# A mixture-of-experts kernel: the first overflowing expert as half a pair behind one unbroken loop, and the first gathers ahead of the shared down product

### What is the reference?

```python
def moe_ffn(h, w_router, b_router, w_gate, w_up, w_down, ws_gate, ws_up, ws_down):
    scores = sigmoid(h @ w_router)
    _, idx = top_k(scores + b_router, TOP_K)            # 6 of 64 experts per token
    sel = take_along_axis(scores, idx)
    wts = ROUTE_SCALE * sel / sum(sel)
    gate = sum(one_hot(idx, N_EXPERTS) * wts[..., None])
    hid = silu(einsum('btd,edf->btef', h, w_gate)) * einsum('btd,edf->btef', h, w_up) * gate[..., None]
    routed = einsum('btef,efd->btd', hid, w_down)
    shared = (silu(h @ ws_gate) * (h @ ws_up)) @ ws_down
    return routed + shared
```

### What was edited?

1. The pair loop is unbroken: one loop of eight iterations (LOOP) in place of two of four.
2. Behind it stands a **half pair** that takes the first entry of the overflow list, always, whether there is one or not. The entries are now (expert, offset) with offsets 64, 128 and 192. VectorE picks the entry's ranks (less the offset) and gate weights into the two columns behind the last expert, so that the gathers of the last two pairs, which before gathered nothing, gather its tokens. Gate goes to PSUM rows 64 to 127 and up to rows 0 to 63 at once; the down product puts its two column halves on the two halves of the rows of bank 6; y_hi and y_lo are 128x512. Its three weight units go through the ring.
3. Further entries are visited behind the half pair, before the last scatter, under a test on their number. Such a visit's weights go to ring slots, and it always computes both token groups. over_w is gone.
4. The first four gathers, and the list's product, stand ahead of the shared down product. The gathers use banks 0 to 3, and ScalarE instead of VectorE copies them; each pair of output blocks waits for its bank's copy.
5. VectorE makes the list ahead of hid of the shared expert; the second `places` follows hid.

```diff
@@ unit plan @@
-        n += 6 * NPAIR
+        n += 6 * NPAIR + 3
@@ TensorE, ahead of the loop @@
+                wait(pe, "sel_ready", l, 1)
+                for i in range(4):
+                    gather(0, i, 0, i)
+                wait(pe, "over_marked", l, 1)
...
                 for b in range(KB):
+                    if b % 2 == 0:
+                        wait(pe, "gather_copied", l, b // 2 + 1)
                     for f in range(2):
                         m = mm(ps[:, b // 2, (b % 2) * TT:(b % 2 + 1) * TT], w[:, f, b * P:(b + 1) * P],
...
-                wait(pe, "sel_ready", l, 1)
-                for i in range(4):
-                    gather(0, i, l * FILLS + max(i - 2, 0), (4, 5, 6, 4)[i])
-                wait(pe, "over_marked", l, 1)
@@ TensorE, behind the loop @@
+                with pe.Fori(0, LOOP, 1) as it:
+                    for p in range(PB):
+                        expert_pair(p, it)
+                left = visits_left(pe)
+                buf, last = (NPAIR // 2) % 2, UNIT_AT["experts", l] + 6 * NPAIR
+                wait(pe, "gather_copied", l, FILLS)
+                wait(pe, "slotT_ready", l, NPAIR + 1)
...
+                for b in range(KB):
+                    for i in range(2):
+                        r = 64 * (1 - i)
+                        m = mm(ps[r:r + 64, 5, 0:DE], hslots[:, buf, b, 0:SLOTS], w[i][:, b, :], start=(b == 0), stop=(b == KB - 1))
...
+                wait(pe, "y_ready", l, NPAIR + 1)
+                scatter()
+                wait(pe, "hid_ready", l, NPE)
...
+                wait(pe, "hidT_copied", l, NPE)
+                unit_full(pe, last + 2)
+                for f in range(2):
+                    for c in range(2):
+                        m = mm(ps[64 * c:64 * c + 64, 6, :], hidT[:, 0, f * SLOTS:(f + 1) * SLOTS], w[:, f, c * 512:(c + 1) * 512],
+                               start=(f == 0), stop=(f == 1))
+                used(m)
+                wait(pe, "slotT_ready", l, NPE + 1)
+                wait(pe, "y_ready", l, NPE + 1)
+                over_visits(pe, left, visit)
@@ ScalarE and VectorE, the half pair @@
+                fn(silu_g[0:SLOTS, 0:DE], ps[SLOTS:P, 5, 0:DE], ACT.Silu).then_inc(S["silu_done"][0], 1)
+                fn(y_hi[:, 0:512], B(6), ACT.Copy, scale=gslot[:, 0:1]).then_inc(S["yhi_done"][0], 1)
+                v.tensor_tensor(hid[0:SLOTS, 0:DE], ps[0:SLOTS, 5, 0:DE], silu_g[0:SLOTS, 0:DE], ALU.mult)\
+                v.scalar_tensor_tensor(y_lo[:, 0:512], B(6), gslot[:, 0:1], y_hi[:, 0:512].bitcast(F32), ALU.mult, ALU.subtract)\
@@ SP, behind the loop @@
+                wait(sp, "over_listed", l, 1)
+                x0 = sp.value_load(over_list[0:1, 0:1], min_val=0, max_val=NE - 1)
+                for i, v_ in enumerate((gate_r, up_r, down_r)):
+                    load(UNIT_AT["experts", l] + 6 * NPAIR + i, v_[l, x0])
```

More of the change, by code:

```diff
@@ new lines, in _ @@
+                with pe.Fori(0, LOOP, 1) as it:
+                    for p in range(PB):
+                        expert_pair(p, it)
[3 more added lines that the diff above has]
+                wait(pe, "slotT_ready", l, NPAIR + 1)
+                w = [slot(last + i).rearrange("p (b n) -> p b n", b=KB) for i in range(2)]
+                for i in range(2):
+                    unit_full(pe, last + i)
@@ L1122, in _ @@
                     tr(ps[:, 4, 0:VROWS], lvec_rows[:], VROWS).then_inc(S["vec_turned"][0], 1)
-                wait(pe, "y_ready", l, NPAIR + 1)
-                scatter(last=True)
+                for b in range(KB):
+                    r = 64 * (b // 4)
+                    for part in (y_hi, y_lo):
+                        m = mm(ps[:, b // 2, (b % 2) * TT:(b % 2 + 1) * TT], part[r:r + 64, (b % 4) * P:(b % 4 + 1) * P],
+                               slotT[r:r + 64, :], start=False, stop=False, skip_group_check=True)
+                    if b % 2:
+                        m.then_inc(S["sums_done"][0], 1)
             for b in range(KB):
@@ new lines, in _ @@
+                with act.Fori(0, LOOP, 1) as it:
+                    for p in range(PB):
+                        expert_pair(p, it)
+                wait(act, "over_listed", l, 1)
+                left = visits_left(act)
+                last = UNIT_AT["experts", l] + 6 * NPAIR
+                unit_done(act, last + 1)
+                fn(silu_g[0:SLOTS, 0:DE], ps[SLOTS:P, 5, 0:DE], ACT.Silu).then_inc(S["silu_done"][0], 1)
+                wait(act, "turned", l, NPE)
+                fn(hidT[:, 0, :], ps[:, 5, 0:P], ACT.Copy).then_inc(S["hidT_copied"][0], 1)
@@ L1370, in _ @@
+                unit_done(act, last + 2)
+                wait(act, "slotT_ready", l, NPE + 1)
+                fn(y_hi[:, 0:512], B(6), ACT.Copy, scale=gslot[:, 0:1]).then_inc(S["yhi_done"][0], 1)
+                over_visits(act, left, visit)
                 act.preload_act_table_set("natural_log_exp_and_others")
@@ L1676, in places @@
                         .then_inc(S["sel_ready"][0], 1)
-                for q in range(2):
-                    places(q, slice(q * GE, (q + 1) * GE), l * (NGRP + 2) + q + 1)
-                    if q == 0:
-                        wait(dve, "ssilu", l, 1)
-                        unit_done(dve, UNIT_AT["shared", l, 1])
-                        sig(v.tensor_tensor(hid[:], B(5), silu_g[:], ALU.mult), "shid")
-                v.scalar_tensor_tensor(over_gate[:], rank[:, :, 0:NE], float(SLOTS), gatew[:, :, 0:NE], ALU.is_ge, ALU.mult)
@@ L1692, in _ @@
[L1692 to L1694 removed]
+                places(0, slice(0, GE), l * (NGRP + 2) + 1)
+                wait(dve, "over_counted", l, 1)
+                flags, nth, mark = (over_s[:, i].rearrange("p (k e) -> p k e", k=NOV) for i in range(3))
@@ new lines, in _ @@
+                wait(dve, "ssilu", l, 1)
+                unit_done(dve, UNIT_AT["shared", l, 1])
+                sig(v.tensor_tensor(hid[:], B(5), silu_g[:], ALU.mult), "shid")
+                places(1, slice(GE, 2 * GE), l * (NGRP + 2) + 2)
+                wait(dve, "over_counted", l, 2)
+                link(v.tensor_copy(over_f[:].rearrange("p i k -> p (i k)"), ps[:, 7, 256:256 + 2 * OVL]))
+                v.tensor_copy(over_list[:, 0:OVL], over_f[:, 0])
+                sig(v.tensor_scalar(over_list[:, OVL:], over_s[:, 1, NOV * NE - 1:], -1.0, 0.0, ALU.add, ALU.max), "over_listed")
@@ new lines, in _ @@
+                with dve.Fori(0, LOOP, 1) as it:
+                    for p in range(PB):
+                        expert_pair(p, it)
+                left = visits_left(dve)
+                wait(dve, "silu_done", l, NPE)
+                v.tensor_tensor(hid[0:SLOTS, 0:DE], ps[0:SLOTS, 5, 0:DE], silu_g[0:SLOTS, 0:DE], ALU.mult)\
+                    .then_inc(S["hid_ready"][0], 1)
+                wait(dve, "hidT_copied", l, NPE)
+                v.tensor_scalar(slotT[:], ps[:, 5, 256:512], 0.0, None, ALU.is_gt)
```

311 lines of the change are left out of this document (169 added, 142 removed).

### What did one profiled run look like?

How to read it: one execution, slowest core, us unless ns; L and a number is a source line. 1 busy time by engine, 2 the same in 40 slices (tenths; PEclk the granted TensorE clock), 3 DMA queues, 4 the chain that set the end, 5 groups by cost and what they waited for, 6 DMA issues and landing times.

```text
span 1512.6 us, 24939 instructions
## 1 busy us (share of the span) xinstructions
PE 1436.5 (95%) x10171; PEld 997.1 (66%) x10171; DVE 401.9 (27%) x782; ACT 303.0 (20%) x567; POOL 42.9 (3%) x79
## 2 busy tenths in 40 slices
PE   5999899999999799999989999999999979999996
PEld 2666778666666466666667678766666656666664
DVE  1231433222222022222234132522222212222223
ACT  2232420111111011111134141211111111111112
POOL 2100003000000000000000100000000000000000
PEclk9999999999999899999999989999999999999999
DMA  9999035999999599999979802389999987999991
GB/s 364 389 402 332 3 112 187 388 420 422 422 420 409 208 384 415 423 421 422 416 269 324 284 28 84 111 324 418 422 422 417 422 324 299 414 422 419 422 421 73
DMA packets 104067, 501.98 MB, mean 332 GB/s; under 512 B 8780, under 2 KB 46032, under 8 KB 48720
## 3 DMA queue, kind: packets, MB, share of 16 engines
q1 hardware_dynamic: 101488, 496.38, 81.8%
q0 software_dynamic: 2528, 4.88, 1.0%
HBM read 499.49 MB, written 1.74 MB: 331 GB/s over the span
## 4 chain that ended last, share of the span: by engine, by line
PE 92%; DMA 3%; ACT 2%; DVE 1%; issue 1%; SPq 0%; POOL 0%; DVEq 0%; ACTq 0%
PE ps L1080 29%; PE ps L1107 15%; PE ps L1002 9%; PE ps L1009 8%; PE ps L714 4%; PE ps L917 4%; PE ps L594 4%; PE ps L724 3%; PE ps L604 2%; PE ps L977 2%; DMA ring<-in_w_in 1%; PE ps L1044 1%; DMA ring<-in_w_ada 1%; PE ps L1061 1%; PE ps L758 1%
## 5 line engine op out<-in xcount | busy, mean ns | idle before, releaser
L1080 PE MATMUL ps<-ring,hslots 128*64 128x256 f32 x4096 | 453.1, 379 | 8.3 <-issue 5.9
L1080 PEld LDWEIGHTS ps<-ring,hslots 128*64 128x64 f32 x4096 | 297.5, 137 | 178.7 <-issue 43.6
L1107 PE MATMUL ps<-ring,hidT 128*64 128x512 f32 x1024 | 233.8, 598 | 0.0
L1002 PE MATMUL ps<-sel,h_hi 128*128 128x256 f32 x544 | 147.8, 306 | 0.0
L1107 PEld LDWEIGHTS ps<-ring,hidT 128*64 128x64 f32 x1024 | 67.8, 136 | 118.2 <-issue 109.6
L1002 PE MATMUL ps<-sel,h_lo 128*128 128x256 f32 x544 | 135.3, 282 | 0.0
L1009 PE MATMUL ps<-slotT,y_hi 128*128 128x256 f32 x528 | 130.0, 284 | 5.1 <-DVE y_lo L1738 5.1
L1009 PE MATMUL ps<-slotT,y_lo 128*128 128x256 f32 x528 | 130.0, 284 | 0.0
L1738 DVE SCALAR_TENSOR_TENSOR y_lo<-ps,gslot,y_hi 128x1024 fp32r<-128x1024 f32 x64 | 82.2, 1284 | 176.3 <-ACT y_hi L1364 176.3
L1002 PEld LDWEIGHTS ps<-sel,h_hi 128*128 128x128 f32 x544 | 103.1, 190 | 24.7 <-issue 24.6
L1722 DVE TENSOR_TENSOR hid<-ps,silu_g 128x256 f32<-128x256 f32 x64 | 27.2, 425 | 344.8 <-ACT silu_g L1353 344.8
(11 more groups left out here) (321 smaller groups left out, 1244.8 us busy)
## 6 DMA issues: line engine op xcount, KB each, us to landing
ring<-in_moe_w_gate SPq DMA_DIRECT2D x128, 1024.0 KB, 7.8
ring<-in_moe_w_up SPq DMA_DIRECT2D x128, 1024.0 KB, 9.5
ring<-in_moe_w_down SPq DMA_DIRECT2D x128, 1024.0 KB, 11.1
ring<-in_w_ada SPq DMA_DIRECT2D x48, 1024.0 KB, 11.8
ring<-in_w_in SPq DMA_DIRECT2D x18, 1024.0 KB, 10.5
ring<-in_w_out SPq DMA_DIRECT2D x8, 1024.0 KB, 10.1
ring<-in_sh_w_gate SPq DMA_DIRECT2D x2, 1024.0 KB, 9.8
ring<-in_sh_w_up SPq DMA_DIRECT2D x2, 1024.0 KB, 11.6
```

Source lines behind the costliest of these rows:

```text
L1002: m = mm(o, part[:, g, b * P:(b + 1) * P], sel01[:, buf, g, :], start=(n == 0), stop=(n == 3))
L1080: m = mm(ps[64 * e:64 * e + 64, 5, h * DE:(h + 1) * DE], hslots[:, buf, b, at:at + SLOTS], w[:, b, :], start=(b == 0), stop=(b == KB - 1))
L1107: m = mm(ps[64 * e:64 * e + 64, 6 + c, :], hidT[:, f, 64 * e:64 * e + 64], w[:, f, c * 512:(c + 1) * 512], start=(f == 0), stop=(f == 1))
```

### How long did it take before?

| | |
|---|---|
| time, median of 3 runs | 1514.52 us (1512.78 to 1517.49) |
| profiled execution, its own time | 1514.39 us |
| its span, first to last instruction | 1512.6 us |
| TensorE busy | 1436.5 us (95%) |
| VectorE, ScalarE busy | 401.9 us (27%), 303.0 us (20%) |
| DMA moved | 501.98 MB, mean 332 GB/s |
| mean granted TensorE clock | 0.979 |

### What happened to the run time?

Run time went down by 3.2%.

The changed kernel takes 1465.28 us (median of 4, 1463.77 to 1466.86) against 1513.76 us before (median of 4 on the same chips): a ratio of 0.9675, 95% interval 0.9655 to 0.9696, 48.5 us less. Forecast were 1468 us within 1463 to 1478. A later set on another chip gave 1464.40 us (median of 6).

A forecast was written before the change was run, and what follows sets the result against it. TensorE was taken to bound the kernel (92% of the chain, no idle time inside the expert loop). 57.7 removed + 4.9 front - 8.1 - 7.8 half pairs - 0.5 clock = 46.2 us, giving 1468 us, range 1463 to 1478.

The forecast's parts named there:

- Removed: Mid-loop overflow visits, all on the path: 30.52 us in layer 0 and 27.21 in layer 1 go, 57.73 us.
- The half pair: Behind the last full pair: its uncovered chain delays the last scatter, costing 7.8 us per layer, 8.1 in layer 0.
- issue: TensorE passing the skipped visit loop before the last scatter: 0.5 us, bounds 0.1 and 2.97 us.
- register load: In front of the half pair's gate and up product: 0.2 us, at least nothing, at most some 1.5 us.
- hand-overs: Between engines in the half pair's chain: some 0.2 us after turning and 0.1 us around y_hi and y_lo.
- The front: Ahead of the pair loop: two TensorE idle pieces and one counts product go, 2.4 us per layer, 4.9 in both.
- The named cover: Ahead of the loop: gathers cover the hid product; the list, moved under the up product, is ready before needed.
- The clock: TensorE's lower clock level after idling in the new tail: 0.5 us added in all, up to 3 us per layer.
- The loads: Expert loop: loads follow TensorE's pace at 420 GB/s; gate loads keep about 7 us of cover.
- the rival: Unbroken loop: loads can't keep up without the visit's pause; at 2% less, 5 us in both layers, 1473 us; chance 0.05.
- Slower rival: Behind the half pair: a second list entry leaves a visit, some 42 us per layer, 1552 us; chance 0.03.
- The sum: Whole kernel: all gains less costs make 46.2 us, from the profiled 1514.39 us to 1468 us, 3.0% less.

The follow-up runs named there:

- Run 2: Changed kernel with only VectorE's order put back, the list made behind hid and the second places; median 1473.83 us.
- run 1: Changed kernel with the order ahead of the loop put back: shared down product first, then gathers, list late; median 1475.44 us.
- Run 7: Changed kernel without the scatter in each full pair, all loads kept; 1453.64 us, one run.
- run 6: Changed kernel with the number of further entries one too high, so each layer makes one visit behind the half pair; 1549.44 us, one run.
- run 8: Changed kernel without the full pairs' scatter and with only half of each gate matrix loaded, same number of loads; 1381.69 us, one run.
- run 4: Changed kernel with half pair but without the register load and the skipped visit loop; median 1461.91 us.

### Why was the prediction right, point by point?

**Removed.** 57.73 us forecast; the two loop stages fell by 58.25. The 0.5 us more are the first pair after the halt, 15.20 against 14.98 us each, which I had not counted.

**The half pair.** Forecast 7.8 us, in L0 8.1. The last scatter starts 10.68 us behind the last full down product in L1 against 2.6 before, 8.1 us later, and 8.3 us later in L0. By pieces: gate and up 3.45, as forecast; scatter 2.11 (1.92); transposes 0.76 (0.46); hidT 0.29 (0.39); down 1.96 (1.8); y_hi 0.70 and y_lo 0.76 (0.60 and 0.69); issue 0.53 (0.5); register load 0 (0.2). The forecast was too short by 0.3 us. Most of that are scatter, transposes and down product, each longer than its row; I read this as steps that nothing follows and that are paid with their whole length, where the rows of the loop show them overlapped. No run tests it. Against it stand 0.2 us for a register load that cost nothing and 0.2 us too much for the hand-overs.

**The front.** Forecast 2.4 us per layer, measured 2.46 between the marks, and 2.7 when it was put back alone. The named cover held: list and hid lay under the up product and the gathers. Run 2 shows that 1.4 of the 2.5 us per layer hang on the move of the list, which the prediction treated as a matter of course.

**The clock** had the wrong sign. I added 0.5 us; the tail of before was the one with a part at the low level (granted 0.75 and 0.81 from 767 to 775 us), the new one kept 1.00, so L0's tail grew by 7.2 us in place of 8.3. The rows of before (columns as in the earlier trace rows):

```profile
767.00:770.00 3.00, 3.00 (x18) 2.91 (x19) 2.65 (x12) 1.33 (x5) 0.00 (x0) 0.75 1.03 369
770.00:775.00 5.00, 4.21 (x15) 3.16 (x14) 2.02 (x8) 2.79 (x7) 0.41 (x1) 0.81 0.77 288
```

That it came out on this side is luck: another kernel with the same tail had it low (run 1), 2.3 us per tail more. The bound of up to 3 us per layer was the right size.

**The loads.** Here the prediction was right by less than it knew. It said that 420 GB/s is need, not a limit, and left 7 us of cover and 5% of chance to the rival. Run 7 shows the limit at 422 GB/s, 14.91 us a pair: the loop has 0.07 us per pair to spare. The 7 us are real, but as a buffer, not as a rate, and they hold for the gate loads alone: in 300 to 480 us of before an up load landed after 9.3 us and a down load after 10.8. That the unbroken loop holds 14.98 us over 32 pairs is the same fact from the other side.

**Slower rival.** Its price, 42 us per layer, was measured as 40 us (run 6). Its condition didn't hold, and the visit was skipped.

**The sum** was 46.2 us; the spans differ by 47.7 and the medians by 48.5. The 1.5 us between the sum and the spans are 0.5 us in the loop, 1.3 in the two tails (they grew by 15.1 us in place of 16.4, by the clock alone), 0.7 in the mixers, and against it 1.1 ahead of the first layer's experts, which the edit didn't touch but for 0.22 us less. In the second execution of the changed kernel the last two pieces are 4.0 and 0.8 us, so that the sum came this close is in part luck.

### What carries over to other kernels?

Work that runs by itself between two halves of a full pipeline costs its whole length and the halt around it, here 7 us with the slower products behind it; put through the same pipeline as one more, smaller stage it costs only its bare chain, here 7 to 8 us in place of 27 to 31. When an engine shows no idle time, that doesn't say that the next resource has room: take some of its work away once and see where the time stops, before spending effort on making it faster. And when a transfer or a product is moved forward, look for what feeds it (here the list) and move that too.

### What did the runs show of the hardware?

**The limit of the loads.** One core's loads of 1 MB units stopped at 422 GB/s, at a DMA share of 1.01 (run 7), while five sixths of the bytes at the same count went at 383 GB/s without a load in the chain (run 8). The Trainium skill (HBM Reference, Specifications (TRN2)) gives about 425 GB/s for a core that streams alone; run 7 agrees.

**The clock from execution to execution.** The same kernel ran its mixers' stage in 186.58 us once and in 183.34 another time. 2.7 of the 3.2 us are one place: the attention scores (L836) took 5.47 us in one and 2.74 us for the same 16 products in the other; the two are the levels of 1.2 and 2.4 GHz. In both executions the granted clock had fallen ahead of them, to 0.50 and 0.54 over 866 to 869 us, with TensorE at work and no wait over 0.8 us in the ten microseconds before. In the first it stayed at 0.50 until 875 us, in the second it was 1.00 from 869 us on. The granted clock in a window that both share, in the first execution (columns as in the earlier trace rows):

```profile
871.00:891.00 20.00, 16.92 (x127) 14.11 (x128) 7.36 (x11) 7.62 (x24) 0.00 (x0) 0.80 0.00 1
```

The same window of the second execution:

```profile
871.00:891.00 20.00, 16.22 (x140) 13.63 (x139) 7.36 (x11) 8.24 (x25) 0.00 (x0) 0.91 0.00 1
```

The same work, in the same order, so the difference is none of the program's; what decides it no run shows. An edit worth under 3 us in this kernel can't be judged from a few medians.

**Branches.** A skipped loop cost TensorE 0.4 us in the bare tail (run 4), and a register load behind queued products nothing. The Trainium skill (Runtime: NRT & Kernel Launch, Instruction fetch mechanics) warns of a fetch on a far jump; whatever this jump over the visit's code cost lies within those 0.4 us. Walking out of the nested loops, in contrast, took 2.55 us in L0 and 2.41 us in L1 in run 6, and 2.97 us before.
